# An expert's first layer as two sums of 512 columns over interleaved halves of w1 and w3

### Which function is being tuned?

```python
D_MODEL = 1024; D_EXPERT = 512; N_EXPERTS = 16; MOE_BLOCK = 128
# for one block x (128 x 1024) of expert e:
#   h = silu(x @ w1[e]) * (x @ w3[e])      # w1, w3: 1024 x 512
#   y = h @ w2[e]                          # w2: 512 x 1024
# y, weighted by the router, is added to the rows of its tokens
```

### What does the change do?

The two unit tiles of the first layer, `wa` and `wb`, hold for each of the 8 row chunks 256 columns of w1 and beside them 256 columns of w3. `wa` has the first halves of the columns, `wb` the second. Each tile is loaded by two DMAs of 1 MB, interleaved. TensorE forms two sums of 512 columns, each of a gate half and the matching half of the third matrix. Silu is done in two activations of 256 columns, and each of VectorE's two products takes its second operand from the same bank.

```diff
-                    sp.dma_start(raw[:, (n % PLACES) * UNIT:][:, 0:UNIT].rearrange("p (k n) -> p k n", k=k),
-                                 w[0, bass.ds(e, 1)].rearrange("o (k p) n -> p (o k) n", p=P)).then_inc(w_loaded[j], 16)
+                    if j < 2:
+                        for s, w in enumerate((w1, w3)):
+                            sp.dma_start(place.rearrange("p (k s n) -> p k s n", k=KC, s=2)[:, :, s, :],
+                                         w[0, bass.ds(e, 1)].rearrange("o (k p) n -> p (o k) n", p=P)[:, :, j * 256:(j + 1) * 256])\
+                                .then_inc(w_loaded[j], 16)
...
-            def gate_up(b):
-                act.wait_ge(S["l1a"], b + 1)
-                act.activation(hsil, ps[:, 2, :], ACT.Silu).then_inc(S["silu_done"], 1)
+            def gate_half(b, k):
+                act.wait_ge(S["l1c" if k else "l1a"], b + 1)
+                act.activation(hsil[:, k * 256:(k + 1) * 256], ps[:, 2 + k, 0:256], ACT.Silu).then_inc(S["silu_done"], 1)
...
                     high(0, place[0] * UNIT, 0)
-                    gate_up(b)
+                    gate_half(b, 0)
                     high(0, place[0] * UNIT, 1)
+                    hidden_high(b, 0)
                     arrived(1, e)
                     act.wait_ge(S["l1b"], b + 1)
                     act.sem_inc(S["load_seen"], 1)
                     high(1, place[1] * UNIT, 0)
-                    hidden_high(b, 0)
-                    act.wait_ge(S["l1c"], b + 1)
-                    act.sem_inc(S["load_seen"], 1)
-                    high(1, place[1] * UNIT, 1)
+                    gate_half(b, 1)
                     turn_out(b + 1)
                     hidden_high(b, 1)
+                    high(1, place[1] * UNIT, 1)
...
             def hidden(b, k):
-                if k == 0:
-                    dve.wait_ge(S["silu_done"], b + 1)
-                dve.wait_ge(S["l1c" if k else "l1b"], b + 1)
-                dve.tensor_tensor(hid[:, k * 256:(k + 1) * 256], hsil[:, k * 256:(k + 1) * 256], ps[:, 3 + k, 0:256], ALU.mult)\
+                dve.wait_ge(S["silu_done"], 2 * b + (k + 1))
+                dve.tensor_tensor(hid[:, k * 256:(k + 1) * 256], hsil[:, k * 256:(k + 1) * 256], ps[:, 2 + k, 256:512], ALU.mult)\
                     .then_inc(S["hid_b" if k else "hid_a"], 1)
...
+                for j, (wh, wl) in enumerate(((wah, wal), (wbh, wbl))):
+                    for k0 in (0, 4):
+                        pe.wait_ge(w_split[j], 2 * e + (k0 // 4 + 1))
+                        for k in range(k0, k0 + 4):
+                            for w in (wh, wl):
+                                pe.matmul(ps[:, 2 + j, :], xTh[:, k * P:(k + 1) * P], w[:, k * HALF:(k + 1) * HALF],
+                                          start=(k == 0 and w is wh), stop=False)
+                        if (j, k0) == (0, 0):
+                            pe.wait_ge(S["xT_ready"], b + 1)
+                        for k in range(k0, k0 + 4):
+                            ins = pe.matmul(ps[:, 2 + j, :], xTl[:, k * P:(k + 1) * P], wh[:, k * HALF:(k + 1) * HALF],
+                                            start=False, stop=(k == KC - 1))
+                        ins.then_inc(S[(("l1a_half", "l1a"), ("l1b", "l1c"))[j][k0 // 4]], 1)
+                        if (j, k0) == (1, 0):
                             pe.wait_ge(S["hid_a"], b + 1)
                             for m in range(2):
                                 h_ins = pe.transpose(ps[:, 5, m * P:(m + 1) * P], hid[:, m * P:(m + 1) * P], ident[:, :])
                             h_ins.then_inc(S["hta"], 1)
```

More of the change, by code:

```diff
@@ L208, in hybrid_block @@
         xTh = sb("xTh", [P, D], F32R)
[L209 to L212, removed]
+        wah = sb("wah", [P, UNIT], F32R)
+        wbl = sb("wbl", [P, UNIT], F32R)
+        wal = sb("wal", [P, UNIT], F32R)
+        wbh = sb("wbh", [P, UNIT], F32R)
         w2h = sb("w2h", [P, UNIT], F32R)
@@ L219, in hybrid_block @@
         sb("row_columns", [P, ARENA - O_E])
-        w_hi, w_lo = (w1h, w3h, w2h), (w1l, w3l, w2l)
+        w_hi, w_lo = (wah, wbh, w2h), (wal, wbl, w2l)
         g2b = at(O_HX + NX * D, None, D)
@@ L294, in hybrid_block, with half_of @@
         hx2_stored, x2_stored, stored = ([sem(f"{n}{i}") for i in range(2)] for n in ("hx2_stored", "x2_stored", "stored"))
[L297 to L302, removed]
+        w_loaded, w_high, w_split = ([sem(f"{n}_{w}") for w in ("wa", "wb", "w2")] for n in ("w_loaded", "w_high", "w_split"))
+        def half_of(unit, k):
             return unit[:, k * (UNIT // 2):(k + 1) * (UNIT // 2)]
+        LOADS = (32, 32, 16)
         def link(eng, chain, ins):
@@ L574, in load_expert @@
             def load_expert(e, turn, first=False):
-                for j, w in enumerate((w1, w3, w2)):
+                for j in range(3):
                     n = 3 * turn + j
@@ L591, in load_expert @@
                     if not (first and turn == 0):
-                        sp.wait_ge(w_loaded[j], 16 * e)
-                    k = KC if j < 2 else 4
-                    sp.dma_start(raw[:, (n % PLACES) * UNIT:][:, 0:UNIT].rearrange("p (k n) -> p k n", k=k),
-                                 w[0, bass.ds(e, 1)].rearrange("o (k p) n -> p (o k) n", p=P)).then_inc(w_loaded[j], 16)
+                        sp.wait_ge(w_loaded[j], LOADS[j] * e)
+                    place = raw[:, (n % PLACES) * UNIT:][:, 0:UNIT]
+                    if j < 2:
[3 more added lines that the diff above has]
+                                .then_inc(w_loaded[j], 16)
+                    else:
+                        sp.dma_start(place.rearrange("p (k n) -> p k n", k=4),
+                                     w2[0, bass.ds(e, 1)].rearrange("o (k p) n -> p (o k) n", p=P)).then_inc(w_loaded[j], 16)
             for e in range(PLACES):
@@ L1111, in high @@
             def high(j, base, k):
-                act.activation(half_of(j, w_hi[j][:, :], k), half_of(j, raw[:, bass.ds(base, UNIT)], k), ACT.Copy).then_inc(w_high[j], 1)
+                act.activation(half_of(w_hi[j][:, :], k), half_of(raw[:, bass.ds(base, UNIT)], k), ACT.Copy).then_inc(w_high[j], 1)
             for j in range(3):
-                act.wait_ge(w_loaded[j], 16)
+                act.wait_ge(w_loaded[j], LOADS[j])
                 for k in range(2):
@@ L1135, in arrived @@
             def arrived(j, e):
-                act.wait_ge(w_loaded[j], 16 * e + 32)
+                act.wait_ge(w_loaded[j], LOADS[j] * e + 2 * LOADS[j])
                 act.sem_inc(S["load_seen"], 1)
@@ L1197, in _ @@
             row_square(2)
-            gate_up(last)
+            gate_half(last, 0)
             row_square(3)
             row_square(4)
+            hidden_high(last, 0)
             row_square(5)
-            hidden_high(last, 0)
+            gate_half(last, 1)
             row_square(6)
@@ L1793, in first_low @@
                 dve.wait_ge(w_high[0], k + 1)
-                dve.tensor_tensor(half_of(0, w1l[:, :], k), half_of(0, raw[:, 0:UNIT], k), half_of(0, w1h[:, :], k).bitcast(F32), ALU.subtract)\
+                dve.tensor_tensor(half_of(wal[:, :], k), half_of(raw[:, 0:UNIT], k), half_of(wah[:, :], k).bitcast(F32), ALU.subtract)\
                     .then_inc(w_split[0], 1)
@@ L1810, in low @@
                 dve.sem_inc(S["load_seen"], 1)
-                dve.tensor_tensor(half_of(j, w_lo[j][:, :], k), half_of(j, raw[:, bass.ds(base, UNIT)], k),
-                                  half_of(j, w_hi[j][:, :], k).bitcast(F32), ALU.subtract).then_inc(w_split[j], 1)
+                dve.tensor_tensor(half_of(w_lo[j][:, :], k), half_of(raw[:, bass.ds(base, UNIT)], k),
+                                  half_of(w_hi[j][:, :], k).bitcast(F32), ALU.subtract).then_inc(w_split[j], 1)
             def hidden(b, k):
-                if k == 0:
-                    dve.wait_ge(S["silu_done"], b + 1)
-                dve.wait_ge(S["l1c" if k else "l1b"], b + 1)
-                dve.tensor_tensor(hid[:, k * 256:(k + 1) * 256], hsil[:, k * 256:(k + 1) * 256], ps[:, 3 + k, 0:256], ALU.mult)\
+                dve.wait_ge(S["silu_done"], 2 * b + (k + 1))
+                dve.tensor_tensor(hid[:, k * 256:(k + 1) * 256], hsil[:, k * 256:(k + 1) * 256], ps[:, 2 + k, 256:512], ALU.mult)\
                     .then_inc(S["hid_b" if k else "hid_a"], 1)
@@ L2389, in expert @@
             def expert(b, e, y_count, more):
-                x_parts, h_parts = (xTh, xTl), (hTh, hTl)
+                h_parts = (hTh, hTl)
                 pe.wait_ge(S["xh_ready"], b + 1)
[L2393 to L2412, removed]
+                for j, (wh, wl) in enumerate(((wah, wal), (wbh, wbl))):
[12 more added lines that the diff above has]
+                        if (j, k0) == (1, 0):
@@ L2416, in expert @@
                             h_ins.then_inc(S["hta"], 1)
-                    ins.then_inc(S[done], 1)
                 if more:
```

### What did one profiled run look like?

One profiled execution on the slowest core, in us unless ns is written; L12 is line 12 of the kernel. 1 busy time (PEld: TensorE's weight loads), 2 busy tenths in 40 slices (PEclk: granted clock), 3 DMA queues, 4 the chain that ended last, 5 costly groups with the idle time before them and its releaser, 6 DMA issues.

```text
span 899.0 us, 15366 instructions
## 1 busy us (share of the span) xinstructions
PE 867.7 (97%) x5532; PEld 737.1 (82%) x5533; DVE 637.7 (71%) x907; ACT 409.8 (46%) x574; POOL 186.8 (21%) x225
## 2 busy tenths in 40 slices
PE   8999999999999999999799999999999999999993
PEld 6789878888996667887688888988898888888882
DVE  1678755699767657567885578499846647599995
ACT  3584456111225422222524265476634525477782
POOL 4042001100000010110042233133313222234333
PEclk9999999999999999999979999999999999999997
DMA  9954566511035123123957969799989587599994
GB/s 342 340 176 125 172 194 196 156 47 48 1 141 188 47 95 117 72 94 125 387 198 227 324 183 359 216 333 377 376 258 314 178 243 239 183 342 376 373 365 160
DMA packets 81844, 195.27 MB, mean 217 GB/s; under 512 B 4407, under 2 KB 12812, under 8 KB 81802
## 3 DMA queue, kind: packets, MB, share of 16 engines
q1 hardware_dynamic: 70656, 158.87, 49.7%
q0 software_dynamic: 8272, 25.84, 11.5%
q10 hardware_dynamic: 2874, 10.01, 2.8%
HBM read 169.57 MB, written 25.71 MB: 217 GB/s over the span
## 4 chain that ended last, share of the span: by engine, by line
PE 84%; DVE 11%; issue 2%; POOL 1%; ACT 1%; DMA 1%; ACTq 0%; POOLq 0%; DVEq 0%
PE ps L2386 28%; PE ps L2047 9%; PE ps L2397 9%; PE ps L2050 7%; PE ps L2402 4%; PE ps L2380 2%; PE ps L2247 2%; PE ps L2238 1%; PE ps L2239 1%; PE ps L2240 1%; DVE arena L1380 1%; PE ps L2189 1%; PE ps L2103 1%; PE ps L2021 1%; PE ps L2066 1%
## 5 line engine op out<-in xcount | busy, mean ns | idle before, releaser
L2386 PE MATMUL ps<-w3h,xTh 128*128 128x256 f32 x368 | 105.9, 288 | 0.0
L2386 PE MATMUL ps<-w3h,xTl 128*128 128x256 f32 x368 | 104.1, 283 | 0.0
L2386 PE MATMUL ps<-w3l,xTh 128*128 128x256 f32 x368 | 104.1, 283 | 0.0
L1112 ACT ACTIVATE w1h<-raw 128x2048 fp32r (+1 forms) x32 | 61.1, 1912 | 60.5 <-PE ps L2402 40.3
L1811 DVE TENSOR_TENSOR w1l<-raw,w1h 128x2048 fp32r<-128x2048 f32 x30 | 68.6, 2286 | 26.9 <-ACT w1h L1112 26.9
L2386 PE MATMUL ps<-w2h,hTh 128*128 128x512 f32 x184 | 77.1, 419 | 0.5
L1112 ACT ACTIVATE w2h<-raw 128x2048 fp32r (+1 forms) x32 | 61.3, 1917 | 28.3 <-PE ps L2386 25.2
L1811 DVE TENSOR_TENSOR w3l<-raw,w3h 128x2048 fp32r<-128x2048 f32 x32 | 73.1, 2287 | 0.0
L745 POOL DMA_INDIRECT x_rows<-arena,block_dst x21 | 49.9, 2374 | 109.2 <-DVE arena L1829 109.2
L2397 PE MATMUL ps<-w1h,xTh 128*128 128x512 f32 x184 | 72.4, 393 | 0.0
L2386 PE MATMUL ps<-w2l,hTh 128*128 128x512 f32 x184 | 72.2, 392 | 0.0
(11 more groups left out here) (411 smaller groups left out, 2147.7 us busy)
## 6 DMA issues: line engine op xcount, KB each, us to landing
raw<-in_w_dram SPq DMA_DIRECT2D x48, 2048.0 KB, 12.3
arena<-in_w_mod_dram SPq DMA_DIRECT2D x32, 512.0 KB, 4.0
arena<-in_x_dram SPq DMA_DIRECT2D x16, 512.0 KB, 9.5
arena<-in_w_mod_dram SPq DMA_DIRECT2D x3, 2048.0 KB, 13.9
arena<-in_w_in_dram SPq DMA_DIRECT2D x6, 1024.0 KB, 6.8
x_rows<-arena ACTq DMA_DIRECT2D x9, 512.0 KB, 2.9
hx_rows<-arena ACTq DMA_DIRECT2D x9, 512.0 KB, 4.4
wo_f<-in_w_out_dram SPq DMA_DIRECT2D x2, 2048.0 KB, 8.6
```

What stands on the lines that cost most here:

```text
L1112: act.activation(half_of(j, w_hi[j][:, :], k), half_of(j, raw[:, bass.ds(base, UNIT)], k), ACT.Copy).then_inc(w_high[j], 1)
L2386: ins = pe.matmul(out_ap, parts[l][:, lhs], w_parts[w][:, cols], start=start and n == 0, stop=stop and n == 2)
```

### How fast was the old version?

| | before |
|---|---|
| median of 3 | 901.26 us |
| profiled execution, span | 899.0 us |
| TensorE matmul busy | 867.7 us (97%) |
| VectorE busy | 637.7 us (71%) |
| ScalarE busy | 409.8 us (46%) |
| DMA, mean rate over the span | 217 GB/s |
| chain that ended last, TensorE's share | 84% |

### What was expected?

The prediction took TensorE as busy nearly throughout the expert stage, with VectorE and DMA nearly full in runs of splitting blocks. It summed 901.3 - 2.5 + 5 = 904 us, range 895 to 918 us.

### What happened to the run time?

About level: a run takes 0.40% more time than it did.

The kernel after takes 906.31 us (median of 10, 904.07 to 908.69), the kernel before, on the same chip, 901.37 us (median of 10, 900.38 to 905.29). The ratio is 1.0040, 95% interval 1.0022 to 1.0058: slower by 0.4%. The profiled executions span 899.0 us before and 904.7 us after.

The account below looks back on a forecast made before the run.

Parts of the forecast that it names:

- 2.5 us won by order and matmuls: Expert stage: 0.2 us lost in 7 splitting blocks, 0.15 us won in 8 others, 0.32 us in 8 without a split.
- 5 us lost by loading: w1 and w3 loads in 1 KB pieces: 0.6 us more for each of about 14, 8 us, 5 us at the end.
- The matmuls, costed by the distance of their starts: Third matrix on TensorE: 5.44 us a block instead of 5.76 us, 0.32 us a block, 7.4 us over 23 blocks.
- the 98 us of the summed durations: Expert-stage matmuls: the gain that listed durations would give, which the prediction rejected because the matmuls overlap.
- 3.8 us had been forecast for 16: Expert blocks outside the 7 losing ones: 0.15 us won in each of 8, 0.32 us in each of 8 without a split.
- 0.2 us lost in each of 7 blocks between two splitting blocks: Runs of splitting blocks: VectorE makes the first gated half behind a 2.29 us split, too late for the new order.
- a half that comes 0.6 us late: Runs of splitting blocks: VectorE's product starts only at 616.09, behind the split from 613.52, about 0.6 us too late.
- the transposes 1.4 us earlier than before: Expert blocks: first pair of transposes comes 12 matmuls after the first sum, 1.4 us earlier, needing the first gated half.
- The estimate of 348 GB/s for 1 KB pieces: DMA in runs of splitting blocks: plateaus of 387 (2 KB) and 410 (4 KB) extended in a line to 1 KB.

### Why was the prediction right in its sum and partly wrong in its steps?

The forecast was 904 us, slower by 0.3%, from 2.5 us won by order and matmuls and 5 us lost by loading. Measured: 906.31 us, slower by 0.4% (0.2 to 0.6%). The main cause of the measured outcome is the new order: TensorE asks for the first gated half 12 matmuls after the first sum, before VectorE has made it, in a block where VectorE is nearly full. Moving the half's transposes 8 matmuls later, and ScalarE's copy of them with it, took the kernel from 1.0040 to 0.9984 of the time before. The small pieces come second: with 2 KB pieces the kernel after stood at 1.0010.

The sum was right in part by luck. The order and the matmuls together, measured with 2 KB pieces, cost 0.1% (from 0.1% won to 0.3% lost) where 2.5 us, 0.3%, had been forecast as won. The pieces cost some 0.30% of the time, 2.7 us, in the kernel after, where 5 us had been forecast. The intervals of the two ratios overlap, so that these shares are rough, but the two misses lie on opposite sides.

Below, a block is taken from one turn of the next block's rows to the next, a splitting block is one in which the next expert's weights are split, and a run is several such blocks one after another.

- **The matmuls, costed by the distance of their starts: the price right, the share that was kept wrong.** With the transposes later, and nothing else in the way, a block takes 17.7 us instead of 18.0 us, as 24 x 0.227 against 48 x 0.12 us says (0.32 us), and nothing like the 98 us of the summed durations came. In the kernel after itself the 7 blocks that had taken 18.0 us won only 0.12 to 0.16 us each, less than half of the 0.32 us forecast for a block without a split. The 6 others that do not lie between two splitting blocks won 0.53 to 0.58 us each instead of 0.15 us: ScalarE now turns out the next block's rows ahead of a weight half, and a short wait of the old order for the second hidden half went with it. The 13 together gave 4.3 us, where 3.8 us had been forecast for 16; that these agree is luck.
- **0.2 us lost in each of 7 blocks between two splitting blocks: the mechanism right, the size wrong.** These seven rose from 18.31 to 18.76 us, 0.44 us each, 3.1 us in all instead of 1.4 us. The forecast set a half that comes 0.6 us late against the 0.32 us won. The transposes came 0.9 us late, 15.7 us into the block instead of 14.8 us, and it is a closed round: VectorE's split holds back the half, the half holds back the second sum, that one the second Silu, and VectorE waits 1.19 us for this and starts the next block's split late. With the transposes later the same blocks took 17.7 us. The forecast also had the transposes 1.4 us earlier than before; by the matmuls ahead of them, 12 x 0.227 against 36 x 0.12 us, it is 1.6 us.
- **The first block: not foreseen, 2.9 us.** There VectorE splits both remaining weight tiles before any product, in either kernel. TensorE waited 3.46 us for the half, instead of 1.57 us with the old order, and ran at a granted clock of 0.61 in the 4 us from 472 us on, where the kernel before had 1.00. Later transposes brought this block from 20.47 to 17.09 us.
- **From the last turn of rows to the end: not foreseen, 3.6 us.** TensorE waited 1.34 us for the half in the last block too, and the extra Silu put ScalarE's squares off. Doing one of those squares in the gap ahead of that Silu gave 0.8 to 0.9 us of it back in the trace. Another 1.3 us are waits of TensorE one block earlier, behind a load for which ScalarE had waited 2.39 us; with 2 KB pieces the stretch was 1.6 us shorter.
- **5 us lost by loading: the rate right, its size and its place in the time wrong.** The estimate of 348 GB/s for 1 KB pieces was met: the plateau stands at 345 to 352 GB/s. But what DMA loses is not paid in a share. In the kernel after, the slow round of 18.76 us gives DMA time to keep up, and the loads show only at the end of the last run, in one block (19.83 us, 18.76 us with 2 KB pieces) and in the one behind it. In the old order, with blocks of 18.3 us, 1 KB pieces alone cost 1.0% (0.7 to 1.4%): two stalls of 5 us at the ends of the two runs. Two DMAs for each matrix with 2 KB pieces cost nothing there (ratio 0.9998). With the later transposes, 1 KB against 2 KB pieces is 900.18 against 895.24 us, or 0.9984 against 0.9907. Larger pieces did not end every stall: with the later transposes TensorE still waited 3.38 us at the end of the last run, against 3.87 us with 1 KB pieces.
- **The two costs hide each other.** Repairing the order alone gave 0.56% of the time, the pieces alone 0.30%, both together 1.33%. The 0.5% by which the last is more than the sum is about as large as its own uncertainty; the traces carry this point. At the end of the first run the pieces cost nothing in blocks of 18.76 us, and 3.5 us in blocks of 17.7 us. With both repaired, the kernel is faster than before by 0.9% (0.6 to 1.2%). It does not compute the layer, as it sums w1 and w3 apart; how to have 2 KB pieces and w1 beside w3 was not tried, so that this is an estimate of what the idea could be worth and not a measured gain.

### What carries over to other kernels?

When a merge of matmuls shortens the fastest engine's part, ask first at which matmul the result of the first sum is needed, and where on the other engines' program order it is made; here a half that comes some 0.6 to 0.9 us late, from an engine busy nearly throughout, returned in each block of a run as a longer round. Where DMA was full for some blocks on end, the smaller pieces were paid as a stall at the end of the run. In the new order there was none at the end of the first run with blocks of 18.76 us, and one of 4.3 us with blocks of 17.7 us, so a load's price must be taken at the new pace, not the old. And an experiment that repairs one of two causes can show the other for the first time: test them together before giving either a number.

### What did the runs show of the hardware?

- The rate of a load went by the length of its contiguous pieces, with all 16 DMA engines busy: near 350 GB/s at 1 KB and 387 GB/s at 2 KB (with two DMAs for each matrix 385 to 393 GB/s), and above 400 GB/s in the stretches that I put down to 4 KB pieces. These rates are of all transfers in a stretch, the gathers and stores of the token rows among them. The Trainium skill, "DMA: Bandwidth & Descriptors", section "Specifications", gives 512 B as the smallest transfer at line rate; by that rule 1 KB pieces would have cost nothing and the old order with them would have stayed at the 903 us of the kernel before on that chip. The measurement, 911.75 us or 1.0% slower, decides against it here.
- Matmuls of 256 columns started 0.120 us apart, of 512 columns 0.227 us, each with its own weight load. The Trainium skill, "TensorE: Matmul & The Clock Gate", section "Back-to-back issue gap", has N/2.4 + 2.5 ns for an isolated gap, an estimate of 109 and 216 ns here; the traces show 11 ns more on each, so that halving their number is worth more than by that formula (0.32 us a block against 0.06 us, the second an estimate from it).
- A wait of TensorE of 3.35 us was followed by a granted clock of 0.72 over the next 6 us (old order, 1 KB pieces), and one of 3.46 us by 0.61 over 4 us (kernel after, first block). That is a mean of the levels 2.4 and 1.2 GHz over the stretch. The same first block took 20.47 us in one execution of the new order and 21.49 us in two others (2 KB pieces; another order in the last block), with clocks of 0.72 and 0.53 from 470 to 476 us, so that about 1 us of the first block goes with the clock and not with the code.
